# Four-layer hybrid trunk on 8 cores: buffers handed over one by one instead of at stage drains, and attention ordered by token blocks and head groups with other work placed between its steps

### Which function is being tuned?

```python
D_MODEL = 1024; DEPTH = 4; D_FF = 4 * D_MODEL; SEQ = 256; DEC_SEQ = 1024; PAST_LEN = 256
for i in range(DEPTH):
    mod_p = jnp.split((silu_ctx @ ada_w[i] + ada_b[i])[:, None, :], 6, axis=-1)
    mod_s = jnp.split((silu_c @ ada_w[i] + ada_b[i])[:, None, :], 6, axis=-1)
    hp = modulate(xp, mod_p[0], mod_p[1])
    hs = modulate(xs, mod_s[0], mod_s[1])
    # op, os_, kc, vc = the mixer i % 4 of (hp, hs), with its caches and weights
    xp = layer_norm(DN_ALPHA * xp + mod_p[2] * op, ln_g[i, 0], ln_b[i, 0])
    xs = layer_norm(DN_ALPHA * xs + mod_s[2] * os_, ln_g[i, 0], ln_b[i, 0])
    fp = squared_relu_mlp(modulate(xp, mod_p[3], mod_p[4]), mlp_w1[i], mlp_w2[i])
    fs = squared_relu_mlp(modulate(xs, mod_s[3], mod_s[4]), mlp_w1[i], mlp_w2[i])
    xp = layer_norm(DN_ALPHA * xp + mod_p[5] * fp, ln_g[i, 1], ln_b[i, 1])
    xs = layer_norm(DN_ALPHA * xs + mod_s[5] * fs, ln_g[i, 1], ln_b[i, 1])
```

### Which lines change?

- **Buffers.** Every SBUF buffer has a byte range in a common space, and whoever claims a range waits for the last users of what lay there. The drains and the mutual waits at stage ends are gone; the Hyena stages claim their region as a whole. The ring has 3 slots in attention and Hyena and 9 in the MLP.
- **Order of attention.** Five or six segments (latent block 1 or 2, head group 0 or 1, the context block last); between their steps other work is placed: projections of the next group, modulation matmuls ("ada"), and the output projection, residual and norm of blocks that are done. The fill uses PSUM banks 6 and 7; scores keep four banks, and outputs have one pair instead of two. In na and gq one copy on VectorE moves the output and its sums out of PSUM, and the reciprocal (now always logarithm and exponential on ScalarE) and the product follow later, from SBUF.
- **Weights.** An output projection's weights are loaded twice per attention layer (two halves, once each) instead of six times; loads of the next layer's first weights stand ahead of the end of the MLP.
- **Layer norm.** The multiplication by g and the addition of b, 128x1024 in float32 each, move from VectorE to GpSimd, which also issues the weight loads. ScalarE's cast for the next stage goes ahead of its in-place normalisation.
- **MLP and Hyena.** Token blocks go 1, 2, 0 (latent first); residuals are done tile by tile. Hyena does the long sequence first.

The core of the diff:

```diff
     def make_plan(self):
-        plan = self.plan = []
-        self.pending = []
-        plan.append(("setup",))
-        self.plan_ada(0, range(4))
-        for t in range(NT):
-            if t % 2 == 0:
-                self.before_xnb()
-            plan.append(("cast", t))
-            if t % 2:
-                self.push_hT((0, "mix", t // 2))
+        self.plan, self.pending = [("setup",)], []
+        self.wnext, self.wn = 3, 9
+        self.plan += [self.w("ada", 0, j) for j in range(4)]
+        self.wnext, self.wn = 0, 3
+        self.first = self.first_weights(0)
...
+        for pair in PAIRS:
+            self.before_xnb()
...
+    def w(self, *wkey):
+
+        at = self.wnext % self.wn
+        self.wnext = at + 1
+        return ("w", wkey, at)
+
+    def first_weights(self, i):
+
+        if i >= self.n_layers:
+            return []
+        kind = KINDS[i]
+        if kind == "gq":
+            return [self.w("qkv", i, 1, 1024), self.w("qkv", i, 1, 0)]
+        if kind == "hy":
+            return []
+        return [self.w("qkv", i, 1, c) for c in (1024, 2048, 0)]
...
+    def place_loads(self, start):
...
+        plan, last, order, after, holder = self.plan, {}, [], {}, {}
+        for n in range(start, len(plan)):
+            for key in used(plan[n]):
+                last[key] = n
+                if key not in order:
+                    order.append(key)
+        for _, key, at in self.first:
+            assert key == order.pop(0)
+            holder[at] = key
+        for key in order:
+            load = self.w(*key)
+            n = last[holder[load[2]]] if load[2] in holder else start
+            after.setdefault(n, []).append(load)
+            holder[load[2]] = key
+        self.plan = plan[:start] + [x for n in range(start, len(plan)) for x in [plan[n]] + after.get(n, [])]
...
     def plan_attn(self, kind, i):
-        plan, L = self.plan, ATT[kind]
+        plan, start = self.plan, len(self.plan)
+        S = TILES[1] + TILES[2]
         plan.append(("a_setup", kind, i))
-        plan.append(("lnbc", i, 0))
-        direct = ("q", "k") if kind == "na" else ()
-        for pi in range(3):
-            if pi == 0:
-                tiles = [0, 1, 2, 3]
-                self.plan_qkv(kind, i, pi, tiles, ("q", "k", "v", "kv"), 0, () if kind == "gq" else ("q",))
-                self.flush_hT()
-                self.plan_ada(i, (4, 5))
-            else:
-                qh = pi - 1
-                if qh == 0:
-                    self.plan_qkv(kind, i, pi, list(range(4, 12)), ("k", "v", "kv"), 0, direct)
-                    self.plan_cache(kind, i)
-                tiles = list(range(4 + 4 * qh, 8 + 4 * qh))
-                self.plan_qkv(kind, i, pi, tiles, ("q",), 4 * qh, direct)
-            if kind == "da":
-                self.plan_da(i, pi)
-            else:
-                self.plan_pairs(kind, i, pi)
-            self.plan_ada(i, ((6, 7), (8, 9), ())[pi])
-            for hf in range(2):
-                plan.append(("w", ("wo", i, pi, hf)))
-            for lt, t in enumerate(tiles):
-                plan.append(("wo", kind, i, pi, lt, t, lt == len(tiles) - 1))
-                if lt % 2:
-                    self.plan_ln(i, 0, (tiles[lt - 1], t), False)
-        plan.append(("phase", kind))
-
-    def plan_ln(self, i, which, pair, last):
+        ada = lambda *js: [[("ada", i, j)] for j in js]
+        groups = lambda gs: [item for g in gs for item in g]
+        oT = lambda blk, g: [[("oT", i, blk, g, h) for h in range(2)]]
+        segs = []
+        if kind == "gq":
+            q = lambda part, g, blk: self.project(kind, i, part, "q", 512 * g, TILES[blk])
+            plan += groups(self.project(kind, i, 1, "kv", 1024, S))
+            self.flush_hT()
+            plan += groups(self.cache(kind, i, 0) + q(1, 0, 1))
+            segs.append((1, 0, q(1, 0, 2) + ada(6, 7)))
+            segs.append((2, 0, q(1, 1, 1) + ada(8, 9)))
+            segs.append((1, 1, q(1, 1, 2) + self.project(kind, i, 0, "kv", 1024, TILES[0]) + ada(4, 5)))
+            segs.append((2, 1, q(0, 0, 0) + self.out_blocks(kind, i, 1)))
+            segs.append((0, 0, q(0, 1, 0)))
+        else:
+            proj = self.project_T if kind == "na" else lambda kind, i, part, cn, col0, blks: self.project(
+                kind, i, part, cn, col0, [t for b in blks for t in TILES[b]])
+            q = lambda g, blk: proj(kind, i, 1, "q", 512 * g, (blk,))
+            k = lambda g: proj(kind, i, 1, "k", 1024 + 512 * g, (1, 2))
+            v = lambda g: self.project(kind, i, 1, "v", 2048 + 512 * g, S)
+            ones = lambda g: [[("ones", i, g)] if kind == "da" else []]
+            context = lambda cn, c0: [x for g in range(2) for x in self.project(kind, i, 0, cn, c0 + 512 * g, TILES[0])]
+            if kind == "na":
+                plan += [("tab", i, 1, 0), ("tab", i, 1, 1)]
+            plan += groups(k(0) + ones(0))
+            self.flush_hT()
+            plan += groups(v(0) + self.cache(kind, i, 0) + q(0, 1))
+            segs.append((1, 0, q(0, 2) + k(1) + ada(6)))
+            segs.append((2, 0, ones(1) + v(1) + self.cache(kind, i, 1) + q(1, 1) + ada(7)))
+            out = [oT(b, g) if kind == "da" else [] for b, g in ((1, 0), (2, 0), (1, 1), (2, 1))]
+            segs.append((1, 1, out[0] + q(1, 2) + ada(8, 9) + context("k", 1024) + ada(4, 5) + out[1]))
+            fill = context("v", 2048) + self.project_T(kind, i, 0, "q", 0, (0,)) + out[2] + self.out_blocks(kind, i, 1)
+            segs.append((2, 1, fill))
+            segs.append((0, 0, self.project_T(kind, i, 0, "q", 512, (0,)) + out[3]))
+        w1 = [[("w", ("w1", i, cc), 6 + cc)] for cc in range(2)]
+        segs.append((0, 1, w1 + self.out_blocks(kind, i, 2)))
+        self.plan_core(kind, i, segs)
+        if kind == "da":
+            plan += groups(oT(0, 0) + oT(0, 1))
+        for g in self.out_blocks(kind, i, 0):
+            for item in g:
+                self.put(item)
+        plan.append(("a_end", kind, i))
+        self.place_loads(start)
+        self.wnext, self.wn = 8, 9
+
+    def put(self, item):
+
+        if item[0] != "ln1":
+            self.plan.append(item)
+            return
+        _, i, which, pair, last = item
         self.before_xnb()
-        self.plan.append(("ln", i, which, pair, last))
+        self.plan.append(item)
...
+    def units(self, kind, blk, g):
+        if kind == "da":
+            return [(g, lt0, h) for lt0 in (0, 2) for h in range(4)]
+        return [(g, pr, seq) for pr in range(4) for seq in range(1 if blk else 2)]
+
+    def plan_core(self, kind, i, segs):
+
+
+        plan = self.plan
+        steps, lag = [], 2
+        for n, (blk, g, fill) in enumerate(segs):
+            for unit in self.units(kind, blk, g):
+                ng = len(self.steps_of(kind, blk, unit))
+                steps += [(n, blk, unit, k, k == ng - 1) for k in range(ng)]
+        places = {}
+        for n, (blk, g, fill) in enumerate(segs):
+            mine = [j for j, st in enumerate(steps) if st[0] == n]
+            spots = [j for j in mine[:max(1, len(mine) - 3)] if steps[j][4] or (steps[j][3] % 3 == 1)]
+            for m, group in enumerate(fill):
+                places.setdefault(spots[m * len(spots) // len(fill)], []).append(group)
+        due, ends = [], [j for j, st in enumerate(steps) if st[4]]
+
+        def score(j):
+            n, blk, unit, k, last = steps[j]
+            plan.append(("s", kind, i, blk, unit, k, last))
+        plan.append(("banks", 6, 2))
         for j in range(2):
-            for hf in range(1 if kind == "gq" else 2):
-                self.plan.append(("ck", kind, i, j, hf))
-                self.plan.append(("qkT", kind, i, 1, "ck", 1024 + 512 * hf, 8 + j))
-            self.plan.append(("cv", kind, i, j))
-
-    def plan_pipeline(self, kind, i, pi, steps, finish, lag):
-
-        plan, due = self.plan, []
-        for n in range(min(2, len(steps))):
-            plan.append(("s", kind, i, pi, *steps[n]))
-        for n, (unit, g, last) in enumerate(steps):
-            plan.append(("v", kind, i, pi, unit, g, last))
+            score(j)
+        for j, (n, blk, unit, k, last) in enumerate(steps):
+            plan.append(("v", kind, i, blk, unit, k, last))
             if last:
-                plan.append(("norm", kind, i, pi, unit))
-                due.append((n + lag, unit))
-            if n + 2 < len(steps):
-                plan.append(("s", kind, i, pi, *steps[n + 2]))
-            while due and due[0][0] <= n:
-                finish(due.pop(0)[1])
-        for _, unit in due:
-            finish(unit)
-
-    def plan_da(self, i, pi):
-
-        plan, ng = self.plan, 1 if pi == 0 else 5
-        units = [(lt0, h) for lt0 in (0, 2) for h in range(8)]
-
-        def finish(unit):
-            plan.append(("fin", "da", i, pi, unit))
...
-
-    def plan_pairs(self, kind, i, pi):
-
...
+    def finish(self, kind, i, blk, unit):
```

(191 more changed lines are left out.)

1400 lines of the change are left out of this document (745 added, 655 removed).

### What did one profiled run look like?

How to read it: one execution, slowest core, us unless ns; L and a number is a source line. 1 busy time by engine, 2 the same in 40 slices (tenths; PEclk the granted TensorE clock), 3 DMA queues, 4 the chain that set the end, 5 groups by cost and what they waited for, 6 DMA issues and landing times.

```text
span 4877.1 us, 53057 instructions; the slowest of 8 cores (4823.5 to 4877.1 us)
## 1 busy us (share of the span) xinstructions
PE 3440.4 (71%) x17988; PEld 1533.5 (31%) x17988; DVE 2327.9 (48%) x3997; ACT 1482.3 (30%) x2322; POOL 251.7 (5%) x305
## 2 busy tenths in 40 slices
PE   3457577994577669955475789947865477874996
PEld 2224343441232224422122234412323333331442
DVE  1363545555134545563445355555305654544556
ACT  2225462212434531134263712233311210112112
POOL 0000000000000000000000000000001100000000
PEclk9678898997785679977686989965777788886998
DMA  8433207503644364213312065011265443335411
GB/s 156 80 48 48 44 1 109 87 9 45 116 64 73 52 98 76 44 26 70 46 18 44 15 96 85 9 37 55 79 131 103 80 103 111 113 91 74 69 27 52
DMA packets 266810, 327.34 MB, mean 67 GB/s; under 512 B 16242, under 2 KB 235923, under 8 KB 266548
## 3 DMA queue, kind: packets, MB, share of 16 engines
q0 software_dynamic: 220624, 258.13, 31.9%
q1 hardware_dynamic: 45924, 65.82, 4.8%
HBM read 509.15 MB, written 26.21 MB: 110 GB/s over the span
## 4 chain that ended last, share of the span: by engine, by line
PE 49%; DVE 15%; DMA 13%; issue 11%; ACT 11%; DVEq 1%; ACTq 0%; SPq 0%; POOL 0%; POOLq 0%
PE psall L949 43%; DMA ring<-ada_w 2%; ACT PT_gq L1451 2%; PE psall L1104 2%; DVE x L1871 1%; PE psall L1151 1%; DVE lnst L1894 1%; ACT xnb L1489 1%; DMA ring<-hy_w_in 1%; ACT PT_da L1451 1%; ACT PT_na L1451 1%; ACT x L1492 1%; DVE x L1902 1%; DVE x L1905 1%; PE psall L1139 1%
## 5 line engine op out<-in xcount | busy, mean ns | idle before, releaser
L949 PE MATMUL psall<-hT,ring 128*128 128x512 bf16 (+1 forms) x4224 | 922.1, 382 | 238.4 <-DVEq L1610 82.7
L949 PE MATMUL psall<-ring,uT 128*128 128x512 bf16 x3072 | 698.7, 390 | 92.0 <-DVE x L1871 92.0
L949 PEld LDWEIGHTS psall<-hT,ring 128*128 128x128 bf16 x4224 | 423.5, 101 | 727.2 <-issue 297.2
L1500 ACT ACTIVATE r<-psall 128x512 f32<-128x512 f32 x384 | 229.4, 597 | 1037.3 <-PE psall L949 1035.6
L1913 DVE TENSOR_TENSOR uT<-r 128x512 bf16<-128x512 f32 x384 | 265.9, 693 | 446.9 <-ACT r L1500 446.6
L949 PEld LDWEIGHTS psall<-ring,uT 128*128 128x128 bf16 x3072 | 306.6, 100 | 477.7 <-issue 137.1
L1865 DVE TENSOR_TENSOR psall<-psall,gate_bc 128x512 f32<-128x512 f32 x480 | 314.7, 693 | 244.1 <-PE psall L949 244.0
L949 PE MATMUL psall<-ring,hT 128*128 128x512 bf16 x1056 | 296.8, 441 | 40.9 <-DVEq L1610 25.9
L1871 DVE TENSOR_TENSOR x<-psall,x 128x512 f32<-128x512 f32 x480 | 296.9, 681 | 0.0
L1481 ACT ACTIVATE lnmv<-lnmv,eps 128x2 f32<-128x2 f32 x48 | 14.3, 298 | 661.2 <-DVE lnmv L1897 661.2
L1560 ACT ACTIVATE v<-psall,sbc,swc 128x256 f32<-128x256 f32 (+1 forms) x72 | 55.6, 778 | 476.7 <-PE psall L949 422.0
(11 more groups left out here) (201 smaller groups left out, 4129.4 us busy)
## 6 DMA issues: line engine op xcount, KB each, us to landing
ring<-mlp_w POOLq DMA_DIRECT2D x64, 1024.0 KB, 13.1
ring<-ada_w POOLq DMA_DIRECT2D x48, 1024.0 KB, 15.7
ring<-hy_w_in POOLq DMA_DIRECT2D x18, 1024.0 KB, 9.9
ring<-da_w_qkv POOLq DMA_DIRECT2D x14, 1024.0 KB, 13.3
ring<-na_w_qkv POOLq DMA_DIRECT2D x14, 1024.0 KB, 11.9
ring<-Cm POOLq DMA_DIRECT2D x12, 1024.0 KB, 7.2
ring<-Sm POOLq DMA_DIRECT2D x12, 1024.0 KB, 6.6
Ht<-Hscr SPq DMA_DIRECT2D x96, 128.0 KB, 5.2
```

Source lines behind the costliest of these rows:

```text
L949: ins = self.pe.h.matmul(out, lhsT=l, rhs=r, start=(start and j == 0), stop=(stop and j == n - 1))
L1500: self.act.h.activation(self.r32[:, self.R32.of(item), :], self.PS[b], AF.Relu).then_inc(*self.a_out.up(*item))
```

### How fast was the old version?

| | us |
|---|---|
| median of 2 runs (4940.71 to 5104.18) | 5022.45 |
| the profiled execution, its own time | 4879.06 |
| its span on the slowest core | 4877.1 |
| TensorE matmul busy (71% of the span) | 3440.4 |
| VectorE busy (48%) | 2327.9 |
| ScalarE busy (30%) | 1482.3 |
| GpSimd busy (5%) | 251.7 |

### Faster or slower?

Run time went down by 8.2%.

| | before | changed |
|---|---|---|
| median | 4976.93 us (10 runs, 4873.28 to 5207.45) | 4592.19 us (13 runs, 4477.08 to 4775.25) |
| ratio of the undisturbed runs | | 0.9185, 95% interval 0.9164 to 0.9205 |
| profiled execution: own time, slowest core | 4879.06, 4877.1 us | 4568.19, 4567.1 us |

The change made the kernel 8.2% faster. Forecast were 4190 us in a range of 3960 to 4420, so the sign was right and the size twice too large: 825 us were expected off the profiled execution, and the undisturbed cores lost about 390.

The account below looks back on a forecast made before the run. Outside the MLPs the order of work, not TensorE's rate, was taken as the bound. Mixers 625 and seams 200 made 825 off the profiled 4879, about 4054; with about 143 added, 4190 us, range 3960 to 4420.

Parts of the forecast that it names:

- projections fill the gaps: Attention mixers: no engine is near full, so projections between attention steps fill gaps, and a busier TensorE has the higher clock.
- the size of that gap: Attention mixers da, na and gq together: forecast to go from 1925 to about 1300 us, 625 saved.
- one stretch of gq: From 2400 us: TensorE busy 51 of 100 us at clock 0.63; at full clock its matmuls would be some 32 us.
- such waits: Attention mixers: values wait for the exponential, outputs have one PSUM pair, VectorE gets a copy per unit in na and gq.
- The seams: Between MLPs and mixers: 50 us off each of three, 50 off the Hyena seams and the end together, 200 in all.
- The drains: At the seams: their removal was counted within the 50 us per seam, with no size of its own.
- the four MLPs, taken to be untouched: MLPs: solid matmul of 295 to 297 us each, which nothing in the change shortens.
- The other side: GpSimd's 192 passes run slow, weight loads queue, fill delays attention; at 10 us a pass about 5200 us; slower 0.04.
- The 143 us: Whole kernel: the measured median stood 143 us above the profiled execution, and about that was added to reach 4190.

### Why the direction was right and the size twice too large

**The main cause of the gain: the other work is spread between the attention steps.** The kernel became 8.2% faster (ratio 0.9185, 0.9164 to 0.9205), some 390 us on undisturbed dies. With the same work in one clump per attention segment, the die took 4763 us instead of 4462, 301 us more, and the three mixers alone took 303 us more, 57 more than in the kernel before. That is the price against a clump in the new order; the clump has other handicaps than the old order had (two PSUM banks for the fill), so it is no exact share of the 390. This step of the forecast, that projections fill the gaps and TensorE's granted clock rises with them, held: in na (neighbourhood attention) the mean clock went from 0.71 to 0.84 while the mixer went from 574 to 494 us, and with the clump it was 0.69.

**The step that failed: the size of that gap.** The forecast took the three attention mixers (da, na and gq) from 1925 us to 1300, 625 off; between the first eviction of a projection and the MLP's first ReLU on core 3 they went from 1858 to 1612 us, 246 off. Even of these, 83 us are no filled gap but a wait of 27.6 us at the end of each mixer, for the last norm and VectorE's drain, which went because the MLP now starts with the blocks that are done. The forecast judged the room by one stretch of gq (grouped-query attention) with TensorE busy 51 of 100 us at a clock of 0.63 and took it to stand for all three mixers. That stretch was projections, without one exponential of an attention step. The stretches of attention steps were different, and not alike. Kernel before, core 3, gq, da (differential attention) and na:

```profile
2460.00:2560.00 100.00, 81.47 (x553) 24.62 (x552) 33.15 (x22) 75.08 (x78) 1.75 (x2) 0.97 0.12 19
410.00:500.00 90.00, 70.80 (x879) 44.87 (x878) 42.10 (x126) 74.13 (x99) 0.00 (x0) 0.95 0.06 9
1450.00:1540.00 90.00, 64.60 (x352) 16.95 (x353) 39.81 (x73) 46.02 (x62) 6.83 (x9) 0.50 0.45 70
```

TensorE was busy 81 of 100 us in gq and 71 of 90 in da, at 0.97 and 0.95 of full clock, and ScalarE was at 75 and 74. A step took 1.13 us in gq and 1.24 in da. Work put in there has a fifth of the time to hide in; the rest adds up. da's first segment has 40 steps, 50 us at 1.24, and with its fill it took 72. In na there was room, as the forecast had it: 65 of 90 us busy at a clock of 0.50, which is the lower of the two levels, so that the same matmuls at full clock would take about 32 us (an estimate, 64.6 times 0.50). na's time was kept up by waits instead, as the next part shows: the forecast named such waits (values for the exponential, the one output pair, VectorE's copy), but took far too little off for them.

**What else kept the mixers long.** Inside the stretches of steps of the changed kernel TensorE was idle 112 us (da), 115 (na) and 151 (gq) by the sum of its waits. For na, core 3, 1080 to 1493 us, the largest (us, times, longest):

```profile
PE psall L1324 <- ACT pt_na L1652: 73.0, 44, 4.6
PE psall L1135 <- DVE x L2101: 13.1, 4, 5.9
PE psall L1324 <- DVE rec_na L2020: 9.2, 5, 5.2
```

Values wait for an exponential, and now and then for an output bank. na's exponentials in turn wait for the bias that VectorE adds to the scores: ScalarE 127.4 us in all. Each engine takes its work in the order of the plan, so a chain of the fill can stand ahead of what a step needs. Here it does in gq, changed kernel, core 3 (start, us, engine):

```profile
2052.60 0.69 DVE L1972 TENSOR_TENSOR tmp_gq<-psall,nm_gq 128x512 f32<-128x512 f32 x1 [0.80 <-ACT nm_gq L1598]
...
2053.39 0.69 DVE L1978 TENSOR_TENSOR tmp_gq<-tmp_gq,nm_gq 128x512 f32<-128x512 f32 x1
2054.19 0.69 DVE L1936 TENSOR_TENSOR tmp_gq<-tmp_gq,rope_gq 128x512 f32<-128x512 f32 x1
2054.80 0.75 DVE L1940 TENSOR_TENSOR tmp_gq<-tmp_gq,rope_gq 128x256 f32<-128x256 f32 x2
2055.66 0.69 DVE L1943 TENSOR_TENSOR st_gq<-tmp_gq 128x512 bf16<-128x512 f32 x1
2056.55 1.23 DVE L2020 COPY rec_gq<-psall 128x1024 f32<-128x1024 f32 x1 [0.20 <-DVE st_gq L1943]
2058.03 0.64 PE L1324 MATMUL psall<-pt_gq,v_gq 128*64 128x512 bf16 x2 [5.84 <-DVE rec_gq L2020]
```

VectorE goes through the norm and rotary of a projected tile (six operations, 3.8 us), and only then makes the copy that frees the one pair of output banks; TensorE stands still for 5.84 us. With da's rotary, gq's q norm and rotary, and na's bias left out, the step stretches of na and gq fell by 46 and 75 us and the die's median to 4300 us; da's fell by 6. Moving only ScalarE's part of the fill behind one more exponential made nothing faster (4501 us). So 121 us hang on these operations, in gq on the fill's chain and in na on the bias within the step: 69 us of TensorE's idle time, and 52 of its busy time through a higher granted clock (0.89 against 0.84). Most of the idle time stayed: 312 us in the three stretches, where it had been about 380, and da's 113 did not move. What holds it stays open; two causes are argued, not shown: scores run only two steps ahead of values, and the last segment of each mixer is nearly serial. That segment has eight short context steps and the output projections of four tiles on two fill banks; it takes 51 to 57 us. For da, na and gq, core 3:

```profile
525.00:582.00 57.00, 28.26 (x188) 14.39 (x188) 41.85 (x110) 20.50 (x40) 0.00 (x0) 0.77 0.00 1
1442.00:1493.00 51.00, 29.91 (x195) 13.55 (x192) 27.33 (x54) 22.39 (x39) 0.00 (x0) 0.81 0.00 1
2404.00:2456.00 52.00, 30.97 (x194) 13.84 (x192) 27.16 (x54) 22.95 (x40) 0.00 (x0) 0.80 0.00 1
```

TensorE is busy 28 to 31 us of each. No run took this segment apart.

**The seams: nearly right, with a term missing.** A seam is the time from an MLP's last ReLU to the next mixer's first eviction. The forecast had 50 us off each of three seams and 50 off Hyena's seams and the end, 200 together. The two seams that can be read alone lost 32 and 46, filters and Hyena with their seams 75, the end 22: 175. Of these, 97 come from g and b on GpSimd, since with them back on VectorE the same places took 97 us more. The weights loaded ahead show in the first seam: before, TensorE waited there 36.8 us for na's first weights, and in the changed kernel not at all. The drains, named in the same breath, are worth little: put back alone at nine stage ends, they cost 26 us (24 to 39 over all executions). The missing term is a price: the four MLPs, taken to be untouched, grew by 45 us from first to last ReLU. With g and b on VectorE they were back at 306 and 307 us each, so most of that is the move's own cost. By which way it reaches TensorE was not taken apart.

**The other side.** It was forecast that slow passes on GpSimd could hold up the weight loads behind them, at 10 us a pass. A pass takes 2.5 us, 474 us in all of a span of 4567 (core 4), and the weight loads behind the passes did not suffer: TensorE's waits for DMAs come to 349 us on core 3, and to 360 with g and b back on VectorE.

**The median.** The 143 us added for the distance between the measured median and the profiled execution came from two runs, so that it was near is partly luck: over ten runs the distance is 98 us, and the changed kernel's median stands 110 to 115 us above its undisturbed runs of 4477 to 4482.

### What carries over to other kernels?

Before pricing an overlap, read the busy share and the granted clock of each kind of stretch separately (here projections and attention steps); a stretch that already has TensorE busy 80 of 100 us at nearly full clock can hide only a fifth of its length, however empty its neighbour is. When work is put between the steps of a pipeline, count what it does on the in-order engines that serve the steps: here a chain of six VectorE operations ahead of the copy that frees an output bank held TensorE for 5.84 us. And moving passes to an idle engine should be priced at both ends, at what it frees and at what it slows.

### What did the runs show of the hardware?

GpSimd's passes slowed VectorE, but only in some operations. In the changed kernel the square of the MLP (0.69 us alone, as in the kernel before; both inputs are in SBUF) was stretched while GpSimd's passes ran. Core 3:

```profile
653.30 5.54 POOL L970 TENSOR_TENSOR x<-x,lnbc 128x1024 f32<-128x1024 f32 x2
653.81 5.59 DVE L2128 TENSOR_TENSOR uT<-r 128x512 bf16<-128x512 f32 x2
```

The kernel before, and then the changed one, over the whole of core 3: the squares, and after them the gate's product and the residual's sum, which have one input in PSUM (min, median, max ns):

```profile
L1913 DVE TENSOR_TENSOR uT<-r x384: 678/693/694, 749.3 to 4728.4; 128x512 bf16<-128x512 f32 x192
```

```profile
L2128 DVE TENSOR_TENSOR uT<-r x384: 677/692/2854, 621.3 to 4369.3; 128x512 bf16<-128x512 f32 x192
```

```profile
L2095 DVE TENSOR_TENSOR psall<-psall,gate_bc x480: 679/690/700, 459.7 to 4420.2; 128x512 f32<-128x512 f32 x160
```

```profile
L2101 DVE TENSOR_TENSOR x<-psall,x x480: 670/680/682, 461.9 to 4421.4; 128x512 f32<-128x512 f32 x160
```

The squares reach 2854 ns; the other two never pass 700, though they run in the same stretches. Squares cost 98 us more in all on core 4 (363.6 against 265.9 us). The Trainium skill (SBUF — State Buffer, section "SBUF: two separate sides") says that a VectorE operation with two SBUF inputs and a GpSimd operation that reads SBUF contend for one port pair, which the first to start holds for its whole instruction. The rows agree: 2854 ns is about a pass of 2.5 us with a part of the square behind it, and the operations with an input in PSUM are untouched. Two inputs in SBUF are not the only case, though. The scaling of the gate (TENSOR_SCALAR), with one tensor input and its output in SBUF, was stretched too: the median went from 427 to 1315 ns, and with g and b on VectorE it was 427 again. Core 3, before and changed:

```profile
L1646 DVE TENSOR_SCALAR gate_bc<-gate_bc x32: 426/427/750, 184.1 to 4479.8; 128x512 f32<-128x512 f32 x32
L1856 DVE TENSOR_SCALAR gate_bc<-gate_bc x32: 426/1315/1799, 383.6 to 4098.5; 128x512 f32<-128x512 f32 x32
```

That the difference lies in the operands, and not in where the operations stand, was not tried alone.

A float32 pass of 128x1024 over two tensors takes 2476 to 2499 ns on GpSimd and 1222 on VectorE, 2.0 times as long.
